# An RWKV-7 pipeline with 12 slots a step instead of 13: one product gives the alpha factors already transposed

### What is the reference?

```python
def rwkv7_scan(r, decay, k, v, kk, a, s0):
    def step(s, inp):
        r_t, w_t, k_t, v_t, kk_t, a_t = inp
        sa = jnp.einsum('bhij,bhj->bhi', s, -kk_t)
        s = (s * w_t[:, :, None, :] + sa[..., None] * (kk_t * a_t)[:, :, None, :]
             + v_t[..., None] * k_t[:, :, None, :])
        return s, jnp.einsum('bhij,bhj->bhi', s, r_t)
    s_fin, out = lax.scan(step, s0.astype(F32), xs)
```

### Which lines change?

The product of slot 11 is split in two. For the A part, `J`'s 64 columns are now the stationary operand and the inverse `TT` the moving one, so the result comes out transposed, the two heads of a direction in the two halves of the PSUM partitions. The other part keeps its form, with 64 moving columns instead of 128. ScalarE copies the first 256 columns of the bank to `K` and the rest to `J`. Slot 12, with its transposes, its bank and its copy, is gone, and the signal for it too; the third part of `key_norm` moves from slot 12 to slot 11. `SLOTS` also sets over how many slots the dense tiles are dealt.

```diff
-SLOTS = 13
+SLOTS = 12
...
                     elif j == 11:
                         got(("TO128", "act"), ("AV", "act"))
                         at = new("Y", 1, "act")
                         for u in range(4):
-                            last = mm(psum[:, at + P * u:at + P * u + P], TT[:, u // 2, u % 2, :], gbuf(q, "J")[:, u, :],
-                                      True, True)
+                            d, h = u // 2, u % 2
+                            mm(psum[half(h), at + P * d:at + P * d + P], gbuf(q, "J")[:, u, 0:64], TT[:, d, h, :], True, True)
+                        for u in range(4):
+                            last = mm(psum[:, at + 256 + 64 * u:at + 320 + 64 * u], TT[:, u // 2, u % 2, :],
+                                      gbuf(q, "J")[:, u, 64:128], True, True)
                         done(last, "Y")
-                    elif j == 12:
-                        pe.wait_ge(act_ta.sem, act_ta[l, q])
-                        at = new("TaT", 1, "act")
-                        for d in range(2):
-                            last = tr(psum[:, at + P * d:at + P * d + P], gbuf(q, "J")[:, d, :])
-                        done(last, "TaT")
...
                     elif j == 11:
-                        J = gbuf(q, "J").rearrange("p (w d) x -> p w (d x)", w=2)
-                        src = bank("Y").rearrange("p (u w x) -> p w u x", u=4, w=2)
-                        nc.scalar.activation(J[:, 0, :].rearrange("p (u x) -> p u x", u=4), src[:, 0, :, :],
-                                             ACT.Copy).then_inc(act_ta.sem, act_ta.mark(l, q))
-                        copy(("Y", l, p, s), J[:, 1, :].rearrange("p (u x) -> p u x", u=4), src[:, 1, :, :])
-                    elif j == 12:
-                        copy(("TaT", l, p, s), flat("K")[:, 0:256], bank("TaT", 256))
+                        src = bank("Y")
+                        copy(("TaT", l, p, s), flat("K")[:, 0:256], src[:, 0:256])
+                        copy(("Y", l, p, s), flat("J")[:, 256:512], src[:, 256:512])
...
-                    elif j == 12:
+                    elif j == 11:
                         dve.wait_ge(act_rn.sem, act_rn[l, p])
                         step(mul(kn[p % 2], kn[p % 2], t_ys))
...
-                for j in (2, 3, 12):
+                for j in (2, 3, 11):
                     key_norm(0, j)
```

### Where does the old version spend its time?

The page is one execution under the profiler, slowest core; times in us unless marked ns, Lnnn a source line. Parts: engine busy times, 40 slices in busy tenths (PEclk is TensorE's granted clock), DMA queues, the critical chain, the costliest instruction groups (busy, mean ns, idle before and its releaser), DMA issues.

```text
span 2942.0 us, 68097 instructions
## 1 busy us (share of the span) xinstructions
PE 2649.7 (90%) x30092; PEld 1585.9 (54%) x30092; DVE 1198.3 (41%) x3073; ACT 988.2 (34%) x2108; POOL 28.5 (1%) x58
## 2 busy tenths in 40 slices
PE   8988888898987889999999888989898788999997
PEld 2555555555554555555555555556555455555554
DVE  2354445544366343211124554555436644321112
ACT  2334433443345353200014444444334534320000
POOL 0000000000000000000000000000000000000000
PEclk9999999999998999999999999999998899999998
DMA  8101101011100000222321000000010000012221
GB/s 305 44 31 47 45 31 46 31 46 36 62 24 27 30 8 22 95 72 65 90 88 38 17 25 24 22 21 25 24 46 24 27 24 15 22 45 65 72 81 61
DMA packets 35924, 141.33 MB, mean 48 GB/s; under 512 B 4592, under 2 KB 4624, under 8 KB 35248
## 3 DMA queue, kind: packets, MB, share of 16 engines
q1 hardware_dynamic: 31968, 115.82, 12.3%
q0 software_dynamic: 3664, 21.14, 2.1%
HBM read 129.97 MB, written 6.98 MB: 47 GB/s over the span
## 4 chain that ended last, share of the span: by engine, by line
PE 78%; ACT 9%; DVE 9%; issue 3%; DMA 1%; POOL 0%; SPq 0%; ACTq 0%; DVEq 0%
PE psum L556 74%; PE psum L559 4%; DVE tmp L1518 2%; ACT tmp L1485 1%; DVE tmp L1510 1%; DVE tmp L1507 1%; ACT tmp L1209 1%; ACT acts L1209 1%; ACT L1204 1%; DMA ring<-units 1%; DVE tmp L1607 1%; DVE tmp L1514 1%; ACT tmp L1349 0%; ACT L1200 0%; ACT tmp L1200 0%
## 5 line engine op out<-in xcount | busy, mean ns | idle before, releaser
L556 PE MATMUL psum<-hT,ring 128*128 128x128 f32 (+1 forms) x3904 | 1198.6, 451 | 14.2 <-DVE hT L1515 7.6
L556 PEld LDWEIGHTS psum<-hT,ring 128*128 128x128 f32 x3904 | 585.0, 194 | 373.1 <-issue 345.4
L556 PE MATMUL psum<-tmp 64*32 64x32 f32 (+7 forms) x9984 | 589.0, 251 | 68.5 <-DVE tmp L1510 24.2
L556 PEld LDWEIGHTS psum<-tmp 64*32 64x32 f32 (+4 forms) x9984 | 449.6, 138 | 196.5 <-issue 72.6
L1209 ACT ACTIVATE acts<-psum 128x128 f32<-128x128 f32 (+4 forms) x378 | 121.1, 334 | 560.7 <-PE psum L556 560.6
L556 PEld LDWEIGHTS psum<-acts 32*32 32x32 f32 (+2 forms) x12480 | 143.0, 107 | 246.3 <-issue 90.7
L1209 ACT ACTIVATE tmp<-psum 128x512 f32<-128x512 f32 (+6 forms) x366 | 183.9, 504 | 261.3 <-PE psum L559 216.7
L556 PE MATMUL psum<-acts 32*32 32x32 f32 (+2 forms) x12480 | 184.2, 195 | 67.1 <-ACT acts L1209 26.6
L556 PE MATMUL psum<-acts,ring 128*128 128x512 f32 (+1 forms) x768 | 210.8, 434 | 0.0
L559 PE MATMUL psum<-con_sb,tmp 128*128 128x128 f32 x760 | 131.2, 290 | 78.5 <-DVE tmp L1510 30.8
L1510 DVE TENSOR_TENSOR tmp<-tmp,psum 128x640 f32<-128x640 f32 x32 | 26.3, 821 | 375.4 <-ACT tmp L1497 205.9
(11 more groups left out here) (159 smaller groups left out, 1991.2 us busy)
## 6 DMA issues: line engine op xcount, KB each, us to landing
ring<-units SPq DMA_DIRECT2D x218, 512.0 KB, 3.6
small_sb<-small POOLq DMA_DIRECT2D x2, 3072.0 KB, 11.8
hT<-xT POOLq DMA_DIRECT2D x1, 2560.0 KB, 12.7
tmp<-xT POOLq DMA_DIRECT2D x8, 320.0 KB, 4.6
x_keep<-hT POOLq DMA_DIRECT2D x8, 320.0 KB, 4.8
tmp<-x_keep POOLq DMA_DIRECT2D x8, 320.0 KB, 3.4
yT<-acts POOLq DMA_DIRECT2D x8, 320.0 KB, 3.2
new_rw<-tmp POOLq DMA_DIRECT2D x8, 128.0 KB, 2.0
```

The source lines that it names most:

```text
L556: return nc.tensor.matmul(out, lhsT, rhs, start=start, stop=stop, skip_group_check=True)
```

### How fast was the old version?

| what | value |
|---|---|
| time, median of 3 runs | 2945.21 us (2937.94 to 2951.93) |
| the profiled execution: time, span | 2943.83 us, 2942.0 us |
| granted clock of TensorE, mean | 0.967 |
| TensorE matmul busy | 2649.7 us (90%) x30092 |
| TensorE weight load busy | 1585.9 us (54%) |
| VectorE busy | 1198.3 us (41%) |
| ScalarE busy | 988.2 us (34%) x2108 |
| TensorE's share of the chain that ended last | 78% |

### What was predicted before the run?

TensorE was taken to set the pace in the RWKV rounds. 35 us saved (containing the 17.2 us wait) against 19 us added gave about 16 to 18 us less: 2928 us, range 2900 to 2955.

### Faster or slower?

New time over old: 0.9964, so close to no change.

The changed kernel took 2938.78 us (median of 20 runs, 2929.28 to 2949.47) against 2949.74 us for the kernel before (20 runs). The ratio is 0.9964, 95% interval 0.9953 to 0.9975: faster by 0.25 to 0.47 per cent, 11 us at the medians. The forecast was 17 us less, most likely over 0.5%. The time lies in the range, but the gain is smaller than said, under 0.5%. The kernel before had a median of 2945.21 us in the three runs that the forecast of 2928 us started from and 2949.74 in twenty, so 4.5 of the 10.8 us between forecast and measured time are the starting point's.

The account below looks back on a forecast made before the run.

Parts of the forecast that it names:

- TensorE sets the pace there: Over the two stretches of RWKV rounds TensorE is the limit, busy 1155.63 of 1289.00 us; the remaining 133 us are waits.
- The added work, 0.47 us a step or 19 us: TensorE in the last slots: product 0.75 us longer, two transposes of 0.28 us gone; 19 us more over 40 steps.
- The wait of 17.2 us for the copy of the A part disappears: Closing transposes waited for the copy of Y, 17.2 us of idle TensorE in 15 of 40 steps; this goes.
- 39 slots without a tile vanish: Tiles dealt over 252 slots instead of 273: 39 of about 148 empty slots vanish, 0.9 us each, 35 us saved.
- The strongest way to the other side: Moved filler lands where waits were already covered: only 17 us go, weight loads cost up to 38 us, about 2966 us.

### Why the sign and the size of the work were right, and the gain too large

The main cause of the measured outcome: the transposes, and with them a round trip from TensorE to ScalarE and back, left the chain of each step. With that alone, the new product and still 13 slots, the kernel took 2940.26 us against 2948.93. In the changed kernel TensorE's idle time in the RWKV rounds fell from 125.7 to 97.0 us, while the longer product added about 19 us of work. The difference is about 10 us; 11 were measured.

**TensorE sets the pace there.** Right. With eight more instructions a step in the product the kernel took 2971.26 us, about 30 us more than the changed one, and idle time stayed at 96.0 us. At equal clock it is 20 to 23 us, what the eight instructions cost by the timeline (0.49 us a step).

**The added work, 0.47 us a step or 19 us.** Right in the sum, but by luck: three wrong sizes cancel. I took 1.74 us for the new product, less 0.99 for the old and 0.28 for the transposes. The product takes 1.53 us: the row that I read as sixteen instructions of 64 weight columns held two forms, and eight of the real kind cost 0.49 us when they were added once more, 0.59 in a row of the kernel before, not 0.79. The old product took 0.89 us in the step compared, and the transposes weren't worth their 0.28 us but 0.17: they took 0.31, and the tile ahead of them was over after 0.86 us instead of 1.00. From the product to the next step it is 2.53 us against 2.06. Over the RWKV rounds of both layers busy time rose by 19.7 us in the execution at a clock of 0.965.

**The wait of 17.2 us for the copy of the A part disappears.** Right, but a wait that disappears needn't give back its time. With the old product kept, 13 slots, and only the transposes moved to slot 1 of the next step, that wait was gone too, and the kernel took 2949.75 us against 2949.64, with 124.4 us idle. Two entries of its list of waits on TensorE had grown, the mask copy (L1659, before L1658) and the waits for which the profile names nothing. That kernel, then the one before:

```profile
PE psum L556 <- issue: 9.3, 16, 1.1
PE psum L556 <- DVE tmp L1659: 7.4, 9, 1.0
```

```profile
PE psum L556 <- issue: 2.7, 5, 0.7
PE psum L556 <- DVE tmp L1658: 1.7, 2, 0.8
```

With 13 slots the time went only where the transposes and their copy were left out: the new product has 100.2 us idle there and a ratio of 0.9969.

**39 slots without a tile vanish, each worth 0.9 us, 35 us with the 17.2 in it.** This is the step that failed. I divided all idle time by all empty slots. The new product with 13 slots, tiles dealt as before, had already lost 25.5 us of idle time; the step from 13 to 12 took 3.2 us more, and the ratios, 0.9969 and 0.9964, can't be told apart. The total is 28.7 us where I said 35, and with 19 us of work that is the gap between 17 us forecast and 11 measured. Slots without a tile have no one price: with the transposes moved to slot 1, dropping the same slot took 14.8 us of idle time. That a tile covers a wait only where one is open would explain both, but no run shows it.

What the waits of the changed kernel are now, in its list of waits (engine, line, waited for, us, times, longest), from the start of the first rounds to 2200 us:

```profile
PE psum L555 <- ACT acts L1205: 31.4, 39, 2.8
PE psum L555 <- DVE acts L1499: 22.0, 27, 2.5
PE psum L555 <- ACT tmp L1205: 15.7, 23, 0.9
...
PE psum L555 <- ACT tmp L1345: 11.4, 12, 1.5
```

The same list of the kernel before:

```profile
PE psum L556 <- ACT acts L1209: 31.6, 40, 2.8
PE psum L556 <- DVE acts L1507: 21.4, 25, 1.6
PE psum L556 <- ACT tmp L1209: 17.3, 23, 0.9
PE psum L559 <- ACT tmp L1360: 17.2, 15, 3.3
...
PE psum L556 <- DVE tmp L1758: 11.0, 9, 2.0
```

The waits of the ladder that builds the inverse (the first two rows) are as long as they were, though the tiles lie closer: that is what my price per empty slot had promised to shorten. What fell beside the 17.2 us are waits on VectorE: the one on the copy of the outputs (L1758, now L1750) went from 11.0 us to 4.1. In the kernel with the new product and 13 slots it was 7.8.

**What stays open.** With the old product and the transposes in slot 1, going from 13 to 12 slots did bring something: a ratio of 0.9944 (at a clock higher by 0.0025) against 1.0005, and 109.6 us idle against 124.4. There the first row of the ladder's waits did shrink, from 31.6 us to 26.2. With the new product the same step brought 3.2 us of idle time. Why a slot is worth 15 us in one case and 3 in the other isn't settled; that the moved transposes delay the chain, so that its waits line up with slots without tiles, would fit, but was not tried. So leaving the round trip out is one way to the gain and not the only one: moving it and dropping the slot did at least as well, without the longer product. The sums are also no finer than a few us: each idle time is from one execution, and the work at full clock from single steps. The clock isn't the cause of the gain: the median over the timed runs is 0.965 for both kernels, in runs taken side by side, and the runs at 0.965 alone have a median span of 2937.6 us with the change and 2948.2 without.

**The strongest way to the other side** was that only the 17 us of waits go while each step costs up to 0.95 us more, which would have been 2966 us. The step cost 0.47 to 0.57, and 28.7 us of waits went.

The Trainium skill, "Perfetto Trace Analysis", section "Identifying the Most-Contended Engine", warns that matmul busy time is not a good measure of how near a kernel is to its limit. No run here measures that distance. What they show is that busy time alone doesn't rank these kernels: it rose from 2649.7 to 2681.8 us between the two pages while the median time fell by 11 us.

### What carries over to other kernels?

In a software pipeline where one engine sets the pace, don't price a removed slot by the average idle time per slot. Here, with the round trip left out, 25 us of idle time went with 13 slots and 3 more with the last one; with the round trip moved, it was 1 us and then 15. The two don't simply add, so try them one at a time and together. Moving a short operation behind its wait may only create the next wait; leaving it out, even for 0.5 us more of product work a step, paid. Moving it and dropping the slot paid as well. Swapping the operands of a product so that the result comes out transposed is a way to leave it out, and its price is read from a step's start to the next step's start, not from the rows of the operations alone.

### What did the runs show of the hardware that I had not expected?

- Two transposes behind a tile of 512 columns cost almost nothing: the tile's next start came after 0.86 us and the transposes took 0.22 us when another tile followed (rows at 1800.00, 1800.86 and 1801.08 us of the kernel before), 1.08 us together. A tile followed by the 64*32 products took 1.00 us alone.
- Eight product instructions with 128*64 weights and 128 moving columns cost 0.49 us when they stood behind eight others, 0.061 each. The other eight of the product, with 128*128 weights and only 64 moving columns, cost 0.94 to 1.04 us (1.53 less 0.49 to 0.59), as much as eight with 128 moving columns in the kernel before (0.89 to 1.00).
- With the same program the span varied by 20 us with the mean granted clock, 2947.7 us at 0.962 and 2927.5 us at 0.969, twice the effect studied here.

```profile
1800.00 1.02 PE L556 MATMUL psum<-hT,ring 128*128 128x512 f32 x2
1800.86 0.38 PE L559 MATMUL psum<-con_sb,tmp 128*128 128x128 f32 x2
1801.08 1.02 PE L556 MATMUL psum<-hT,ring 128*128 128x512 f32 x2
```
